# Late norms: the weights' sums with the shift column by sixteen one-column matmuls on TensorE

**Trace summary.** One profiled execution on the slowest core, in us unless ns is written; L12 is line 12 of the kernel. 1 busy time (PEld: TensorE's weight loads), 2 busy tenths in 40 slices (PEclk: granted clock), 3 DMA queues, 4 the chain that ended last, 5 costly groups with the idle time before them and its releaser, 6 DMA issues.

```text
span 1293.0 us, 17963 instructions
## 1 busy us (share of the span) xinstructions
PE 1255.4 (97%) x6173; PEld 983.4 (76%) x6173; DVE 858.0 (66%) x1302; ACT 546.5 (42%) x996; POOL 41.6 (3%) x47
## 2 busy tenths in 40 slices
PE   5999999999999999999999999999999999999997
PEld 3677777668788878788888666667788888888886
DVE  2657666758988888855548777765876666663332
ACT  5543444444533333322234566664543333332222
POOL 2000000003000000000020000000300000000000
PEclk7999999999999999999999999999999999999998
DMA  9624334332556656556532111123233333333332
GB/s 309 193 66 130 121 126 131 111 102 82 163 189 193 194 190 196 161 186 192 166 94 61 40 31 41 30 60 98 67 113 95 94 94 95 95 93 104 90 91 93
DMA packets 241013, 154.43 MB, mean 119 GB/s; under 512 B 38153, under 2 KB 232174, under 8 KB 237882
## 3 DMA queue, kind: packets, MB, share of 16 engines
q1 hardware_dynamic: 240954, 153.63, 39.9%
HBM read 151.47 MB, written 2.14 MB: 119 GB/s over the span
## 4 chain that ended last, share of the span: by engine, by line
PE 84%; DVE 8%; ACT 3%; SPq 2%; issue 2%; DMA 1%; POOL 0%; DVEq 0%; ACTq 0%; POOLq 0%
PE pj L1692 71%; PE ov L1946 3%; PE sc L1890 3%; PE tr L1918 2%; DVE wl L1128 2%; PE sc L1902 1%; SPq L529 1%; ACT wh L711 1%; DVE ada_w_sb L1169 1%; DVE tmp L1245 1%; ACT tmp L855 1%; DMA first_ada<-in_ada_w_dram 1%; DVE nmax L1314 1%; PE ov L1831 0%; DVE hl L1226 0%
## 5 line engine op out<-in xcount | busy, mean ns | idle before, releaser
L1128 DVE TENSOR_TENSOR wl<-raw,wh 128x1024 fp32r<-128x1024 f32 (+2 forms) x214 | 237.7, 1111 | 246.9 <-ACT wh L711 243.0
L711 ACT ACTIVATE wh<-raw 128x1024 fp32r<-128x1024 f32 (+2 forms) x214 | 204.4, 955 | 441.4 <-PE pj L1692 438.1
L1692 PE MATMUL pj<-hh,wh 128*128 128x512 f32 x928 | 370.2, 399 | 3.8 <-issue 2.7
L1692 PE MATMUL pj<-hh,wl 128*128 128x512 f32 x928 | 362.1, 390 | 0.0
L1692 PE MATMUL pj<-hl,wh 128*128 128x512 f32 x928 | 361.4, 389 | 0.0
L1692 PE MATMUL pj<-gh,wh 128*128 128x512 f32 x576 | 229.0, 398 | 1.1 <-DVE rope_sb L1614 0.5
L1692 PE MATMUL pj<-gh,wl 128*128 128x512 f32 x576 | 225.1, 391 | 0.0
L1692 PE MATMUL pj<-gl,wh 128*128 128x512 f32 x576 | 224.8, 390 | 0.0
L1692 PEld LDWEIGHTS pj<-hh,wh 128*128 128x128 f32 x928 | 174.3, 188 | 43.9 <-issue 9.7
L1692 PEld LDWEIGHTS pj<-hh,wl 128*128 128x128 f32 x928 | 174.2, 188 | 37.2
L1692 PEld LDWEIGHTS pj<-hl,wh 128*128 128x128 f32 x928 | 174.6, 188 | 33.0
(11 more groups left out here) (214 smaller groups left out, 1134.6 us busy)
## 6 DMA issues: line engine op xcount, KB each, us to landing
raw<-in_ffn_w_in_dram SPq DMA_DIRECT2D x88, 512.0 KB, 3.9
ada_w_sb<-in_ada_w_dram SPq DMA_DIRECT2D x40, 1024.0 KB, 5.1
raw<-in_ffn_w_out_dram SPq DMA_DIRECT2D x32, 448.0 KB, 3.5
raw<-in_fox_w_in_dram SPq DMA_DIRECT2D x24, 512.0 KB, 3.9
first_ada<-in_ada_w_dram SPq DMA_DIRECT2D x16, 512.0 KB, 9.0
raw<-in_ffn_w_out_dram SPq DMA_DIRECT2D x16, 512.0 KB, 3.6
raw<-in_fox_w_o_dram SPq DMA_DIRECT2D x8, 512.0 KB, 3.8
raw<-in_mla_w_o_dram SPq DMA_DIRECT2D x8, 512.0 KB, 3.7
```

What stands on the lines that cost most here:

```text
L711: act.activation(wh[:, n0 % 2, 0:kt, :], raw[:, n0 % 2, 0:kt, :], ACT.Copy).then_inc(w_hi, 1)
L1128: dve.tensor_tensor(wl[:, n0 % 2, 0:kt, :], raw[:, n0 % 2, 0:kt, :], f32(wh[:, n0 % 2, 0:kt, :]), ALU.subtract).then_inc(w_lo, 1)
L1692: ins = pe.matmul(bank_[:, :], (wl if term == 2 else wh)[:, s, kt, :], (rl if term == 1 else rh)(kt), start=start and j == 0, stop=stop an ...
```

**Starting point.**

| what | before |
|---|---|
| time, median of 3 runs (lowest to highest) | 1294.53 us (1294.26 to 1295.54) |
| profiled execution: its time, its span | 1294.75 us, 1293.0 us |
| TensorE matmuls busy | 1255.4 us (97%) |
| VectorE busy | 858.0 us (66%) |
| ScalarE busy | 546.5 us (42%) |
| GpSimd busy | 41.6 us (3%) |
| mean granted TensorE clock | 0.99 |
| share of the chain that ended last: TensorE, VectorE | 84%, 8% |
| load of one weight chunk (512 KB), issue to landing | 3.9 us |

**Computes.**

```
h = rms_norm(x) * (1.0 + scale) + shift      # scale, shift: one value per channel
x = x + gate * f(h)                          # f begins with h @ w_in
```

**Change tried.** GpSimd's products, additions and all waits for them are removed. TensorE instead multiplies each of the 8 unsplit tiles of a chunk with the matching shift column, accumulating in one column of PSUM, for both chunks, at the place where it had summed GpSimd's result over the partitions. The load that overwrites the first of the two chunks waits for these matmuls (`c_p`).

```diff
-            def shift_sum(n0, side, k):
-
-                c0 = 2 * SUM_OPS * (k - 1) + side * SUM_OPS
-                prod = tmp[:, 4:6, :].rearrange("p a (j q) -> p (a j) q", q=P)
-                pool.wait_ge(raw_in[n0 % 2], landed(n0, 0, 0))
-                if c0:
-                    pool.wait_ge(c_acc, c0)
-                pool.tensor_tensor(prod[:, :, :], raw[:, n0 % 2, 0:DT, :],
-                                   mod[:, k, 0:DT].rearrange("p (t o) -> p t o", o=1).broadcast_to([P, DT, P]),
-                                   ALU.mult).then_inc(c_acc, 1)
-                for step, half in enumerate((4, 2, 1)):
-                    pool.wait_ge(c_acc, c0 + step + 1)
-                    pool.tensor_tensor(prod[:, 0:half, :] if half > 1 else shift_w[:, side:side + 1, :],
-                                       prod[:, 0:half, :], prod[:, half:2 * half, :], ALU.add).then_inc(c_acc, 1)
...
             def up(i, j):
                     slot_free(i * 2 + (C_UP[l] + j))
+                    if isinstance(i, int) and (i, j) == (1, 0):
+                        sp.wait_ge(c_p, 1 if l == 0 else 3)
...
                 slot_free(C_MA + j)
+                if j == 2:
+                    sp.wait_ge(c_p, 2)
                 load(C_MA + j, DT, mla_w_a[0][:, c0:c0 + P])
...
             def z_take(j, n, C, T):
 
-                act.wait_ge(c_acc, C_SUM[n] + 2 * SUM_OPS)
                 act.wait_ge(mm, C + j + 1)
...
                 if late is not None:
-                    dve.wait_ge(c_acc, C_SUM[norm_n] + 2 * SUM_OPS)
                     split(late + 1)
...
-                    if nxt is not None and j == 0 and norm_n in U0:
-                        dve.wait_ge(c_acc, C_SUM[norm_n] + SUM_OPS)
...
-                        if nxt is not None and j == 4 and norm_n in U0:
-                            dve.wait_ge(c_acc, C_SUM[norm_n] + SUM_OPS)
...
                 spread(n)
-                pe.wait_ge(c_acc, C_SUM[n] + 2 * SUM_OPS)
+                k = U_MOD[n]
                 for side in range(2):
-                    ins = pe.matmul(SC[1][:, side:side + 1], shift_w[:, side, :], ones[:, 0:1], start=True, stop=True)
+                    pe.wait_ge(w_hi, C + side + 1)
+                    for kt in range(DT):
+                        ins = pe.matmul(SC[1][:, side:side + 1], raw[:, (C + side) % 2, kt, :], mod[:, k, kt:kt + 1],
+                                        start=kt == 0, stop=kt == DT - 1)
                 ins.then_inc(c_p, 1)
```

More of the change, by code:

```diff
@@ L105 @@
 U_MOD = {1: 1, 2: 2, 5: 3}
-SUM_OPS = 4
-C_SUM = {1: 0, 2: 2 * SUM_OPS, 5: 4 * SUM_OPS}
 V_C = 0
@@ L221, in h_tile @@
             return (hh if high else hl)[:, kt, :]
-        shift_w = diag[:, 0:2 * P].rearrange("p (s q) -> p s q", q=P)
         def z_tile(j):
@@ L337, in build @@
         z_c = sem("z_c")
-        c_acc = sem("c_acc")
         c_p = sem("c_p")
@@ L592, in mlp @@
                 if l:
-                    with sp.Fori(0, FFT) as i:
+                    for n in range(4):
+                        up(n // 2, n % 2)
+                    with sp.Fori(2, FFT) as i:
                         for j in range(2):
@@ L698, in _ @@
                 pool.tensor_copy(k32(1)[row0:row0 + ROPE, :], k32(0)[HD:MQ, :]).then_inc(kr_twin, 1)
-            late_norm(3, C_UP1)
         @block.scalar
```

**After the run.** New time over old: 1.0078, so slower.

| | before | after |
|---|---|---|
| median (lowest to highest), 5 runs each | 1295.54 us (1294.26 to 1296.36) | 1305.89 us (1302.82 to 1308.6) |
| profiled execution: its time, its span | 1294.75 us, 1293.0 us | 1303.21 us, 1301.4 us |
| TensorE busy | 1255.4 us | 1263.6 us |
| GpSimd busy | 41.6 us | 8.9 us |
| mean granted TensorE clock, profiled execution | 0.99 | 0.99 |

The ratio is 1.0078 (95% interval 1.0064 to 1.0093): the change makes the kernel 10.4 us slower by the medians. Two things stand out. The profiled execution is 8.4 us longer in span, 2 us less than the medians say. And the times after reach over 5.8 us, those before over 2.1 us; the runs at 1302.82 and 1303.21 us had mean clocks of 0.992 and 0.990, those at 1305.89 to 1308.6 us 0.985 to 0.987.

A forecast was written before the change was run, and what follows sets the result against it. The prediction took TensorE to bound the kernel where the change acts. Added loads, less waits removed, plus the later load gave 1294.5 + 9.3 - 1.9 + 0.8 = 1302.7 us, between 1300.0 and 1305.6.

The forecast's parts named there:

- a one-column float32 matmul as two weight loads of 0.11 us: TensorE's queue, each late norm: sixteen matmuls are 32 loads, 28 more than before, adding 3.1 us, 9.3 us for three.
- the waits that go away: TensorE's gaps of 0.44 us, and 0.39 and 0.45 us, in first and third norm: gain about 1.9 us in all.
- the cost of the load that now waits for the sums: Third chunk's load lands 3.9 us later; fourth chunk's product lags 0 to 0.6 us more per norm, 0.8 us in all.
- the last sum: Whole kernel: 1294.5 us plus 9.3 added loads, less 1.9 waits removed, plus 0.8 for the later load, gives 1302.7 us.
- the range: Whole kernel's time after the change: between 1300.0 and 1305.6 us; slower by over 0.2% was given 0.91.
- the one operation of 1.75 us: VectorE's norm, right ahead of the last output tile: 1.75 us beside GpSimd's passes, where others of its kind take 0.75 us.

**Why the prediction was right in its direction and short in its size.**

The main cause of the slowdown of 10.4 us (from 1295.54 to 1305.89 us) is TensorE's own time, in two parts: about 7.7 us of queue time, net of what was won back, and the rest from a lower clock. The 28 more weight loads per late norm stand in the queue of the engine that bounds the kernel: 3.63 us instead of 0.51 us per norm, 9.4 us in all, of which the faster chain ahead of them won back 2.3 us. And in most executions (eight of ten, to judge by their times and mean clocks; one of them was traced) the granted clock falls to half during or just behind that block, so that for some 3 to 5 us products start 0.43 us apart instead of 0.23. Two traced executions of the same code, one with the clock held in all three norms and one with it lost in all three, have spans of 1301.4 and 1306.3 us. Of these 4.9 us about 3.9 were lost in and behind the three blocks and 1.1 at a further dip of the clock at the end of the latent attention; the slower one was 0.2 us ahead when the first block began.

- The prediction costed a one-column float32 matmul as two weight loads of 0.11 us and put 3.1 us on each norm. Right: 32 loads took 3.63 us where 4 took 0.51. With one matmul per chunk instead of eight the kernel took 1295.3 us beside 1296.26 us before, so on balance nothing else in the change slows it.
- It put the waits that go away, for GpSimd's sums and for VectorE slowed by GpSimd, at 1.9 us, in the first and third norm only. Right within half a microsecond: 1.09 and 1.21 us, and nothing in the second.
- It put the cost of the load that now waits for the sums at 0.8 us in all. About right: the three stretches from the sums to the fourth chunk's product grew by 9.97 us where the blocks account for 9.36, and with one matmul per chunk they were still 1.3 us longer than before. With the load freed and the same block on the rounded high parts of the weights, the kernel took 1305.93 us against 1306.92 beside it, intervals overlapping. That rules the load out as the main cost; the size of its share is not settled by the times.
- The step that failed is the last sum, 1294.5 + 9.3 - 1.9 + 0.8 = 1302.7 us. It priced every product at the rate of the trace before, where the clock was 1.00 through all three norms, and had no term for what the new block does to that clock. The sum describes the executions in which the clock held (1302.82 and 1303.21 us, two of ten), and the range ended at 1305.6 us, 0.3 us below the median of 1305.89. Not all of the miss is the clock's: 1.0 us of the 3.2 us between 1302.7 and the median lies in the starting point, since the kernel before took 1295.54 us beside the changed one and not 1294.5. As a difference the sum said 8.2 us, and 10.4 were measured; the queue, the waits and the load came to 7.7 us in the traced execution that kept its clock, which leaves 2.7 us. So it is partly luck that the two executions with the clock held lie within 0.5 us of 1302.7: they are 7.3 and 7.7 us above the kernel before, not 8.2.

That the block, and not chance, lowers the clock rests on three runs. With the same 32 loads per norm strewn among the products, the clock stayed at 1.00 in all three norms of the traced execution and the kernel took 1300.6 us, against 1305.93 us for the same matmuls in one block (both on the high parts of the weights, the load free). With 14 products of 512 columns in place of 14 one-column matmuls the clock held too, the five times lay within 0.6 us, and the kernel was 7.8 us slower than the kernel before, not 10.3: so of the slowdown about 2.5 us, taken as the difference of these medians, belong to the clock. With the block made twice the clock fell to 0.50 inside it in all three norms, and the kernel took 1328.07 us. That the clock falls is surer than what it costs: 2.5 us by these medians, though the 14 products take 0.5 us more in all than the loads they replace; 3.9 us between the two traced executions of the changed kernel; up to 5.3 us between the block and the strewn matmuls, where dips outside the norms count as well.

The Trainium skill describes such a gate in "TensorE: Matmul & The Clock Gate", Part 1, "The HAM clock gate": one of two clock levels by how busy the engine has been lately, judged on a schedule that "doesn't reset when your kernel starts". The two levels agree with the traces here (0.50 and 1.00). The free schedule would explain why one execution kept its clock in all three norms and another lost it in all three with the same code; no run here shows the schedule itself, so that part stays open. Open, too, is why this block lowers the clock: by the rows TensorE was busy without a gap while it ran.

**What to carry to other kernels.**

Work moved from an idle engine to the one that bounds the kernel costs its full queue time, however small it looks: 96 records of one-column matmuls on TensorE cost more than the 2.3 us that were gained by taking 32.7 us of busy time from GpSimd, because TensorE had waited for little of that. Price a block of one-column matmuls twice, once by its weight loads and once by what the products behind it lose if the clock falls; read the granted clock in the windows behind it, in more than one traced execution. Where such matmuls are needed, strew them among wide ones: here they cost the same loads, and the clock stayed up in the traced execution. That kernel was still 4.0 us slower than the one with the sums on GpSimd.

**What the runs showed of the hardware that was not expected.**

- TensorE can be busy without a gap by the profile's rows (3.30 of 3.30 us in the block) and still have its clock halved right behind it. For the clock a stretch of one-column matmuls was not the same as a stretch of wide products: in the traced execution with a span of 1306.3 us it fell at all three blocks, in that of 1301.4 us at none, and with 14 wide products of 3.30 us in the same place at none.
- The clock also falls outside the late norms: to 0.53 at 259 to 262.6 us in the execution of the changed kernel that kept it in all three norms, and to 0.51 at 263.5 to 267 us in that with the wide products. A lower mean clock of an execution is therefore no proof by itself that a given stretch lost it.
- A one-column matmul costs the same 0.11 us per load, with the clock at 1.00, whether it stands in a block or between products of 512 columns.
- GpSimd and VectorE slowed each other, and it was the one that began second that paid. In the kernel before, a chunk's split that began just behind GpSimd's multiplication took 2.86 us, and where the split began first it took 1.23 us and the multiplication 2.84 us instead of 1.90 (timelines before, GpSimd and VectorE; the same again at 667 and 911 us):

```profile
295.99 1.90 POOL L679 TENSOR_TENSOR tmp<-raw,mod 128x1024 f32<-128x1024 f32 x1 [287.14 <-DMA raw<-in_ffn_w_in_dram]
296.11 2.86 DVE L1128 TENSOR_TENSOR wl<-raw,wh 128x1024 fp32r<-128x1024 f32 x1 [0.16 <-ACT wh L711]
...
904.90 1.23 DVE L1128 TENSOR_TENSOR wl<-raw,wh 128x1024 fp32r<-128x1024 f32 x1 [1.08 <-ACT wh L711]
905.05 2.84 POOL L679 TENSOR_TENSOR tmp<-raw,mod 128x1024 f32<-128x1024 f32 x1 [180.89 <-DMA raw<-in_ffn_w_in_dram]
```

  The first of these splits took 1.23 us once GpSimd was out. The prediction counted only the one operation of 1.75 us. The "GPSIMD Engine Reference" of the Trainium skill, Key points, says the two engines share their memory interfaces and contend where VectorE has two inputs in SBUF; the 2.86 us against 1.23 agree with it.
